# A trunk kernel: recurrence without a state product in each first chunk, scores in quadrants, zero rows stored early, an output block with four operand sets

## The chip, the cores and the metric

The kernel runs on one core of a Trainium2 chip. The metric is the device time of one execution in microseconds; three runs of the kernel before are given, and one further execution was profiled.

## The reference, cut to what matters

One layer of a hybrid trunk on 128 context and 512 latent tokens of width 2048. Its third token mixer is a bidirectional RWKV-7 recurrence with 16 heads of 64:

```
def wkv_scan(r, w, k, v, a, b, s0, reverse):
    def step(S, xs):
        sa = einsum('bhvk,bhk->bhv', S, a_t)
        S = S * w_t + sa[..., None] * b_t + v_t[..., None] * k_t
        return S, einsum('bhvk,bhk->bhv', S, r_t)
...
o = outs[0] + outs[1]
o = ((o - mu) * rsqrt(var + GN_EPS)) * rw_ln_w + rw_ln_b
o = (o + bonus) * gate
```

Context scans start from a zero state, so the first chunk of each has no state to multiply with; latent scans start from a given state. After it come an output projection, a router and 16 experts whose results are added up by token, into rows that must be zero before.

## The kernel before, in words

Everything is float32. The program is a row of blocks with a barrier between them. Three matter here.

**`block_rwkv` (the recurrence, from L1068).** The 640 tokens are cut into 10 chunks of 64 (NCK; the first NCP = 2 are context). A unit u is one pair of heads in one direction, 16 in all; the two heads sit on partitions 0 to 63 and 64 to 127, and `heads` (L1373) issues one product for each. The order of work is written out by hand: `plan(u)` (L1086) lists the jobs of a unit with "slots" between them, and `timeline(u)` (L1115) puts the steps of two chains into the slots: the second five chunks of unit u-2 (old) and the first five of unit u-1 (new). Each engine walks the same list and takes what is its own, so PE, ScalarE (ACT), VectorE (DVE) and POOL each work in that order. In the trace a product in float32 is two records.

A unit begins with the jobs "w" and "a" of the next unit (decays, L1399: row halves by column halves of the array), then five jobs "sc" of two chunks (L1408): b and k of a chunk against its a and r, each for two heads, 8 products of 64 by 64 by 128 into one of four rotating PSUM banks (rw_rot). DVE multiplies each bank by a mask into rw_sc (L1590). Between the first and the second stands "scan", DVE's running sum for the next unit (L1610), which waits for POOL's `shift` (L1281). POOL's `start` (L1314) makes rw_tt from the first five chunks' scores, then from the last five's; DVE turns it into rw_tm (L1582), and PE starts the inversion jobs "x" and "d", five levels for each half.

A chain's step has three stages. "pw" (L1435) puts products of scores, of tokens and of the state rw_st into rw_zo and rw_wu, ScalarE scales the state (L1535) and copies rw_wu out; "u" multiplies by the inverse; "z" finishes the step, and DVE makes the next state (L1654; L1652 where the latent part begins). At a chain's first step DVE clears the state by a memset in the place of "pw" (L1641), and PE's state products wait for that:

```
if i == 0 and s == "pw":
    nc.vector.memset(st[:, k, :], 0.0).then_inc(s_ready[k], 1)
    dve.wait_ge(spread, 3 * v + 1)
```

POOL makes the constants at the start, 79 instructions chained one after another (MADE); DVE waits for the last before its first instruction, and ScalarE for DVE's.

**`block_rwkv_output` (the output block, from L1692).** Per head pair p, SP loads r, k, o and v (4 of 320 KB) into one of NB = 3 sets; PE forms mean, bonus, variance and gate products, POOL r times k, ScalarE the square, Ln and Exp, DVE centres and scales. Variance and what follows are one pair behind the mean. SP stores the pair and waits for the store to land before it loads pair p+3 (L1745). Ahead of the stores of pairs 2, 3 and 4 it issues three 1 MB slabs of the output projection's weights. POOL clears an 8 KB per partition tile and stores it five times to the experts' sum rows, one after each of the bonus products 2 to 6 (L1778).

**`block_output_and_middle`** is the output projection; its first product needs 1 MB of rows (L1916) which SP loads when the output block has ended.

Of the kernel before, what the change touches and what calls it, by code (L numbers as in the profile page):

```python
# [20 lines left out]
P = 128  # L21
D = 2048
# [1045 lines left out]
def block_rwkv(nc, z_d, kk_d, par_d, w2, a2, state, ident_d, o_raw_d, state_out):  # L1068
# [17 lines left out]
    def plan(u):  # L1086
# [17 lines left out]
        return [i for i in items if i is not None and i not in skip]  # L1104

# [32 lines left out]
    with ExitStack() as ctx:  # L1138
# [31 lines left out]
        osum = sb("osum", [P, T])  # L1170
        rot = ctx.enter_context(nc.psum_tensor("rw_rot", [P, R, 512], F32))
# [15 lines left out]
        MADE = 79  # L1187
# [8 lines left out]
        def _(sp):  # L1196
# [25 lines left out]
            load(0)  # L1222
            for q in range(NPAIR):
# [15 lines left out]
            sp.wait_ge(fo_out, 16 * 2 * NPAIR + 1)  # L1239

        @block.gpsimd
        def _(pool):
            ch = Chain(pool, tinit)
            ch.link(nc.gpsimd.memset(halves[:], 0.5))
# [69 lines left out]
            def start(u, b):  # L1314

                n = MADE + 3 * (2 * u + b)
                pool.wait_ge(dve_ev, RANK[G["sc", (BC * b + BC - 1) // 2, u]])
# [44 lines left out]
        def _(pe):  # L1362
# [16 lines left out]
            def run_job(key):  # L1379
                kind, b, u = key[0], key[1], key[-1]  # L1380
                g = G[key]
                bank = rot[:, g % R]
                before = [JOBS[g - R]] if g >= R else []
                if kind == "x":
                    lv = key[2]
                    pe.wait_ge(turned, 10 * u + 2 * lv + b + 1)
                elif kind == "d":
                    before.append(("x", b, key[2], u))
# [19 lines left out]
                elif kind == "sc":  # L1408
# [3 lines left out]
                    for i in range(2):  # L1412
                        c = 2 * b + i
                        for j in range(2):
                            mm = heads(bank[:, (2 * i + j) * P:(2 * i + j + 1) * P], bk[:, u % 2, j * NCK + c, :],
                                       aq[:, u % 4, c].rearrange("p i t -> p (i t)"), True, True)
# [10 lines left out]
            def stage(v, i, s):  # L1427
# [7 lines left out]
                if s == "pw":  # L1435
                    if i == 0:
                        emptied([("bk", 2, v), ("vt", 1, v - v % 2), ("sc", NCK // 2 - 1, v)])
                    pe.wait_ge(s_ready[k], q + (i > 0))
# [34 lines left out]
        def _(act):  # L1473
# [27 lines left out]
            def halve(u, dst, c0, c1, other):  # L1501

                act.wait_ge(dve_ev, RANK[G["sc", (c1 - 1) // 2, u]])
# [22 lines left out]
            def stage(v, i, s):  # L1526
# [3 lines left out]
                if s == "pw":  # L1530
                    if i + 1 < NCK:
                        e = (ec if i == NCP - 1 else ecp)[:, v % 4, c:c + 1]
                        act.wait_ge(spread, 3 * v + 1)
                        act.wait_ge(s_ready[k], q + 1)
# [11 lines left out]
                else:  # L1546
                    act.wait_ge(z_done[k], q + 1)
                    if i + 1 < NCK:
                        act.wait_ge(s_ready[k], q + 2)
# [26 lines left out]
        def _(dve):  # L1576
# [7 lines left out]
            def empty(key):  # L1584
# [4 lines left out]
                if kind == "sc":  # L1589
                    nc.vector.tensor_tensor(sc[:, u % NS, 2 * b:2 * b + 2].rearrange("p c i n -> p (c i) n"), bank.rearrange("p (i n) -> p i n", n=2 * CK),  # L1590
                                            mask[:, d:d + 1, :].to_broadcast([P, 4, 2 * CK]), ALU.mult).then_inc(dve_ev, 1)
                    return
# [42 lines left out]
            def stage(v, i, s):  # L1635
# [4 lines left out]
                if i == 0 and s == "pw":  # L1640
                    nc.vector.memset(st[:, k, :], 0.0).then_inc(s_ready[k], 1)  # L1641
                    dve.wait_ge(spread, 3 * v + 1)
                if s != "z":
                    return
                if i + 1 == NCK:
                    return
                dve.wait_ge(z_done[k], q + 1)
                z, old = zo[:, k, 0:DH], ste[:, k, :]
                if i == NCP - 1:
                    nx = ORDER[k][i + 1]  # L1650
                    nc.vector.scalar_tensor_tensor(fs[:, k, :], z, ec[:, r, c:c + 1], old, ALU.mult, ALU.add)
                    nc.vector.tensor_tensor(st[:, k, :], s0[:, r, :], ec[:, r, nx:nx + 1].to_broadcast([P, DH]), ALU.mult).then_inc(s_ready[k], 1)  # L1652
                else:
# [38 lines left out]
def block_rwkv_output(nc, z_d, o_raw_d, par_d, g2, w_out, ring, res_in, ring_in, o_d, ffn_d, mod_d, gains, cst_d):  # L1692
# [5 lines left out]
    H, NB = T // 2, 3  # L1698
    with ExitStack() as ctx:
# [3 lines left out]
        def sem(name):  # L1703
            return nc.alloc_semaphore("ro_" + name)
# [8 lines left out]
        zero, zeroed, zero_out = sb("zero", [P, D]), sem("zeroed"), sem("zeroout")  # L1713
# [11 lines left out]
        def _(sp):  # L1725
# [4 lines left out]
            def weights(p):  # L1730
                sp.dma_start(w_res[:, p, :], w_out[0, p * P:(p + 1) * P, :]).then_inc(res_in, 16)
                for n in range(2 * p, 2 * p + 2):
                    load_w_out(sp, w_out, w_ring, ring_in, n, RES)

            sp.dma_start(par[:], par_d).then_inc(once, 16)
            sp.dma_start(sx[:], z_d[ZX + 1]).then_inc(once, 16)
            sp.dma_start(g2s[:], g2[0]).then_inc(once, 16)
            for p in range(NB):
                load(p)
            for p in range(NPAIR):  # L1740
                if 2 <= p < 2 + RES:
                    weights(p - 2)
                sp.wait_ge(done, p + 1)
                sp.dma_start(o_d[8 + p], o[:, p % NB, :]).then_inc(out, 16)
                if p + NB < NPAIR:  # L1745
                    sp.wait_ge(out, 16 * (p + 1))
                    load(p + NB)
# [717 lines left out]
```

## Time and profile before

| what | us |
|---|---|
| median of 3 runs (lowest, highest) | 3256.4 (3242.61, 3261.71) |
| profiled execution | 3255.5 |
| its span | 3253.8 |
| recurrence, from the span's start | 1031.3 to 1676.5 |
| output block, to the first product of the projection | 1676.5 to 1799.8 |

Rows give times from the span's start. Engines are PE (matmul), PEld (weight load), DVE, ACT, POOL; SPq is the queue on which SP issues DMAs. "[2.68 <-X]" means that the engine stood idle for 2.68 us until X let it go. PEclk is the granted TensorE clock as a share of full speed.

### The profile page before, as it was taken

The page shows a single profiled execution, that of the slowest core. Times are in us where ns is not written, and L with a number is a line of the kernel's source. Part 1 is how long each engine was busy: PE and PEld are TensorE (multiplying, and loading weights), DVE is VectorE, ACT ScalarE, POOL GpSimd, SP SyncE. Part 2 cuts the span into 40 slices and gives each one's busy share as a digit, 9 for nine tenths or more (in the row PEclk, how much of TensorE's full clock was granted, in tenths as well). Part 3 has the DMA queues.
Part 4 walks back from the last instruction along what each step waited for, and adds up shares of the span by engine and source line. Part 5 has one row for each costly group of instructions (what it writes and reads, how often), then busy time and mean ns, then how long its engine had stood idle before and what let it go on. Part 6 is the DMA issues. An engine that isn't in the chain of part 4 may idle for free. (4 is left out here: it accounts for less than half of the span.)

```text
span 3253.8 us, 66031 instructions
## 1 busy us (share of the span) xinstructions
PE 2811.8 (86%) x28705; PEld 1648.3 (51%) x28705; DVE 1365.9 (42%) x2290; ACT 562.0 (17%) x1462; POOL 429.1 (13%) x523
## 2 busy tenths in 40 slices
PE   5799899999676788888864899959999899999993
PEld 1466677667354788888842345423333233323330
DVE  1677668667333566666632111332223222322223
ACT  2100000000323244444433011100000000000002
POOL 0100000000045434443321000000000000000000
PEclk8899999999778699999977999979999999999996
DMA  9567555553353000001026787859999999999997
GB/s 411 197 199 221 173 192 179 211 200 140 119 132 94 21 23 27 27 30 45 9 102 258 278 302 283 357 195 389 390 412 409 358 411 411 410 407 397 410 418 299
DMA packets 224650, 776.44 MB, mean 239 GB/s; under 512 B 55362, under 2 KB 119577, under 8 KB 155826
## 3 DMA queue, kind: packets, MB, share of 16 engines
q1 hardware_dynamic: 212818, 712.28, 57.0%
q0 software_dynamic: 11248, 60.87, 6.3%
q8 instruction: 174, 2.85, 0.4%
q14 instruction: 42, 0.34, 0.0%
q10 hardware_dynamic: 368, 0.10, 0.0%
HBM read 711.00 MB, written 62.18 MB: 238 GB/s over the span
## 5 line engine op out<-in xcount | busy, mean ns | idle before, releaser
L2199 PE MATMUL ex_ps<-experts_ring,ex_xe 128*32 128x512 f32 (+1 forms) x4608 | 676.9, 601 | 48.7 <-DMA experts_ring<-in_w_up 27.6
L2201 PE MATMUL ex_ps<-experts_ring,ex_xe 128*32 128x512 f32 (+1 forms) x1536 | 676.4, 601 | 0.0
L2199 PEld LDWEIGHTS ex_ps<-experts_ring,ex_xe 128*32 128x32 f32 (+1 forms) x4608 | 214.2, 107 | 496.4 <-issue 479.0
L476 DVE SCALAR_TENSOR_TENSOR pj_macc<-pj_mring,head_cond_t,pj_macc 128x1024 f32<-128x1024 f32 x240 | 297.0, 1279 | 183.2 <-DMA pj_mring<-in_w_ada 183.2
L2214 PE MATMUL ex_ps<-experts_ring,ex_hidt 128*32 128x512 f32 (+1 forms) x2304 | 335.3, 596 | 6.9 <-DVE ex_hidt L2281 6.9
L2216 PE MATMUL ex_ps<-experts_ring,ex_hidt 128*32 128x512 f32 (+1 forms) x768 | 334.8, 596 | 0.0
L549 PE MATMUL pj_ps<-head_hT,head_ring_in 128*128 128x320 f32 x1104 | 312.5, 436 | 6.6 <-DVE head_hT L449 4.2
L1997 PE MATMUL om_ps<-experts_ring,om_ot 128*128 128x512 f32 x640 | 287.8, 611 | 11.1 <-DMA om_ot<-scratch_o 11.1
L2303 DVE SCALAR_TENSOR_TENSOR ex_hid<-ex_hid,ex_gcol,ex_ps 80x512 f32<-80x512 f32 x16 | 11.9, 743 | 593.6 <-ACT ex_hid L2246 593.6
L549 PEld LDWEIGHTS pj_ps<-head_hT,head_ring_in 128*128 128x128 f32 x1104 | 210.9, 191 | 96.7 <-DVE head_hT L449 6.5
L2214 PEld LDWEIGHTS ex_ps<-experts_ring,ex_hidt 128*32 128x32 f32 (+1 forms) x2304 | 107.5, 106 | 225.7 <-issue 217.8
L549 PE MATMUL pj_ps<-pj_t,pj_s 128*128 128x320 f32 x736 | 211.2, 441 | 6.6 <-DVE pj_t L455 6.6
L1997 PEld LDWEIGHTS om_ps<-experts_ring,om_ot 128*128 128x128 f32 x640 | 124.7, 197 | 167.1 <-issue 155.0
L549 PEld LDWEIGHTS pj_ps<-pj_t,pj_s 128*128 128x128 f32 x736 | 141.6, 194 | 73.0 <-issue 10.9
L2201 PEld LDWEIGHTS ex_ps<-experts_ring,ex_xe 128*32 128x32 f32 (+1 forms) x1536 | 162.7, 107 | 0.0
L2168 POOL DMA_INDIRECT scratch_ffn<-ex_y,experts_tok x16 | 23.0, 1438 | 995.1 <-ACT ex_y L2257 995.1
L2281 DVE STREAM_TRANSPOSE ex_xe<-experts_h2t 32x512 f32<-32x512 f32 x192 | 134.7, 702 | 16.5 <-PEq L1874 8.3
L2246 ACT ACTIVATE ex_hid<-ex_ps 80x512 f32<-80x512 f32 x32 | 17.3, 589 | 675.7 <-PE ex_ps L2201 675.7
L434 ACT COPY pj_stage<-pj_ps 128x320 f32<-128x320 f32 x23 | 9.8, 427 | 684.8 <-PE pj_ps L549 684.8
L1376 PE MATMUL rw_rot<-rw_tt,rw_xm 64*64 64x32 f32 x3200 | 122.1, 222 | 2.9 <-DVE rw_xm L1597 1.4
L1376 PE MATMUL rw_rot<-rw_tm,rw_near 64*64 64x32 f32 x2560 | 98.2, 222 | 22.8 <-DVE rw_tm L1582 22.8
L1376 PEld LDWEIGHTS rw_rot<-rw_tt,rw_xm 64*64 64x64 f32 x3200 | 112.0, 140 | 6.5 <-DVE rw_xm L1597 6.4
(365 smaller groups left out, 4081.7 us busy)
## 6 DMA issues: line engine op xcount, KB each, us to landing
experts_ring<-in_w_gate SPq DMA_DIRECT2D x128, 1024.0 KB, 20.7
experts_ring<-in_w_up SPq DMA_DIRECT2D x128, 1024.0 KB, 22.6
experts_ring<-in_w_down SPq DMA_DIRECT2D x128, 1024.0 KB, 21.1
experts_ring<-in_w_out SPq DMA_DIRECT2D x68, 1024.0 KB, 6.6
pj_mring<-in_w_ada SPq DMA_DIRECT2D x64, 1024.0 KB, 9.3
head_ring_in<-in_w_in SPq DMA_DIRECT2D x23, 2048.0 KB, 7.8
ada_ring<-in_w_ada SPq DMA_DIRECT2D x16, 2048.0 KB, 19.5
scratch_z<-pj_stage POOLq DMA_DIRECT2D x19, 640.0 KB, 8.2
```

The source lines that it names most:

```text
L476: a = nc.vector.scalar_tensor_tensor(acc, w, scalar, acc, ALU.mult, ALU.add)
L549: mm = pe.matmul(bank(name, b)[:, 0:TH], a[:, k, :], h[:, k, :], start=(k == 0), stop=(k == KH - 1))
L1376: mm = pe.matmul(out[rows], lhs[rows], rhs[rows], start=start, stop=stop, **kw)
L1997: mm = pe.matmul(ps[:, banks(t) + h, :], ot[:, t % 2, k, :], w[:, h * 512:(h + 1) * 512], start=(k == 0), stop=(k == KD - 1))
L2168: pool.indirect_dma_start(out=ffn_rows, out_offset=bass.IndirectOffsetOnAxis(ap=tok[:, e:e + 1], axis=0), in_=y[:], in_offset=None, comput ...
L2199: pe.matmul(ps[rows, bank, :], xe[:, k, rows], cols, start=(k == 0), stop=(k == KD - 1))
L2201: mm = pe.matmul(ps[96:96 + rows.stop - rows.start, bank, :], xe[:, k, rows], up[:, g1], start=(k == 0), stop=(k == KD - 1))
L2214: pe.matmul(ps[rows, 3 + c, :], hidt[:, k, rows], w[:, c * 512:(c + 1) * 512], start=(k == 0), stop=(k == 7))
L2216: mm = pe.matmul(ps[96:96 + rows.stop - rows.start, 3 + c, :], hidt[:, k, rows], w[:, 3 * 512:4 * 512], start=(k == 0), stop=(k == 7))
L2246: nc.scalar.activation(hid[0:M, h * 512:(h + 1) * 512], ps[0:M, 2 * h, :], ACT.Silu).then_inc(silu_done, 1)
L2281: tr = nc.vector.transpose(dst[32 * q:32 * q + 32, :, 32 * g:32 * g + 32], src(g, q))
L2303: nc.vector.scalar_tensor_tensor(half, half, gcol[:], up1[:] if h else ps[0:M, 1, :], ALU.mult, ALU.mult).then_inc(hid_done, 1)
```

## The change

In the recurrence:

- The first chunk of a chain has no memset, no state products and no scaled state; the new state is z times the decays. Counts of state events start at 0 for it (`ready`).
- Scores of b and k go to two banks: b's with input and output on the same partition half, k's crossed (input rows 0 to 63 to output rows 64 to 127, and the reverse). A job has four chunks, so there are three, each with two evictions: "sc" one mask product of 128 partitions, "sk" two of 64 partitions that move the halves back. Slots and waits follow.
- The zero tile is cleared first in POOL's chain, and SP stores it five times after the first loads.

In the output block: NB = 4; pair 0 is loaded before the gate weights; one weight slab is issued per pair, nine in all; the wait for a store has moved behind it, to the next pair; POOL has no zero rows.

```
@@ plan
-        items = [w0, a0, w1, a1, "slot", ("sc", 0, u), "scan", "slot"]
-        for b in (1, 2):
-            items += [("sc", b, u), "slot", "slot"]
-        items += [("sc", 3, u), "half0", "slot", "slot", "turn0", ("sc", 4, u), "slot", ("x", 0, 0, u), "slot", "half1", fill[0][0], "slot"]
+        items = [w0, a0, w1, a1, "slot", ("sc", 0, u), ("sk", 0, u), "scan", "slot", "slot", "slot"]
+        items += [("sc", 1, u), ("sk", 1, u), "half0", "slot", "slot", ("sc", 2, u), ("sk", 2, u), "turn0", "slot", "slot", ("x", 0, 0, u), "slot"]
+        items += ["half1", fill[0][0], "slot"]
@@ SP and POOL at the start
+            sp.wait_ge(tinit, 1)
+            for t in range(NT):
+                sp.dma_start(ffn_d[t], zero[:]).then_inc(zero_out, 16)
+            ch.link(nc.gpsimd.memset(zero[:], 0.0))
@@ PE, scores
+                    cross = rot[:, (g + 1) % R]
+                    for i, c in enumerate(scored(b)):
+                        at, last = slice(i * 2 * CK, (i + 1) * 2 * CK), c == scored(b)[-1]
+                        rhs = aq[:, u % 4, c].rearrange("p i t -> p (i t)")
+                        mm = heads(bank[:, at], bk[:, u % 2, c, :], rhs, True, True)
+                        if last:
+                            mm.then_inc(job, 1)
+                        for h, rows in enumerate(HEADS):
+                            mm = pe.matmul(cross[HEADS[1 - h], at], bk[rows, u % 2, NCK + c, :], rhs[rows], start=True, stop=True)
@@ PE, stage pw
-                    heads(wv, sc[:, n, c, 1, 0:CK], vk, True, False)
-                    pe.wait_ge(s_ready[k], q + 1)
-                    heads(wv, aq[:, v % 4, c, 0, :], st[:, k, :], False, True).then_inc(w_done[k], 1)
-                    heads(ov, st[:, k, :], aq[:, v % 4, c, 1, :], False, False, skip_group_check=True)
+                    mm = heads(wv, sc[:, n, c, 1, 0:CK], vk, True, i == 0)
+                    if i:
+                        mm = heads(wv, aq[:, v % 4, c, 0, :], st[:, k, :], False, True)
+                        heads(ov, st[:, k, :], aq[:, v % 4, c, 1, :], False, False, skip_group_check=True)
+                    mm.then_inc(w_done[k], 1)
@@ DVE, evictions of "sc" and "sk"
+                    if kind == "sc":
+                        nc.vector.tensor_tensor(sc[:, u % NS, c0:c0 + m, 0, :], src, keep, ALU.mult).then_inc(dve_ev, 1)
+                        return
+                    for h, rows in enumerate(HEADS):
+                        a = nc.vector.tensor_tensor(sc[rows, u % NS, c0:c0 + m, 1, :], src[HEADS[1 - h]], keep[HEADS[1 - h]], ALU.mult)
+                    a.then_inc(dve_ev, 1)
@@ DVE, stage
-                if i == 0 and s == "pw":
-                    nc.vector.memset(st[:, k, :], 0.0).then_inc(s_ready[k], 1)
-                    dve.wait_ge(spread, 3 * v + 1)
+                if i == 0:
+                    dve.wait_ge(spread, 3 * v + 1)
...
+                elif i == 0:
+                    nc.vector.tensor_tensor(st[:, k, :], z, ecp[:, r, c:c + 1].to_broadcast([P, DH]), ALU.mult).then_inc(s_ready[k], 1)
@@ the output block, SP
             sp.dma_start(par[:], par_d).then_inc(once, 16)
             sp.dma_start(sx[:], z_d[ZX + 1]).then_inc(once, 16)
+            load(0)
             sp.dma_start(g2s[:], g2[0]).then_inc(once, 16)
-            for p in range(NB):
+            for p in range(1, NB):
                 load(p)
             for p in range(NPAIR):
-                if 2 <= p < 2 + RES:
-                    weights(p - 2)
+                if p:
+                    sp.wait_ge(out, 16 * p)
+                    if p - 1 + NB < NPAIR:
+                        load(p - 1 + NB)
+                weights(p)
                 sp.wait_ge(done, p + 1)
                 sp.dma_start(o_d[8 + p], o[:, p % NB, :]).then_inc(out, 16)
-                if p + NB < NPAIR:
-                    sp.wait_ge(out, 16 * (p + 1))
-                    load(p + NB)
+            weights(NPAIR)
```

## Rows read from the trace of the kernel before

**Rows 1.** Windows: us, PE, PEld, DVE, ACT, POOL busy (x), PEclk, DMA share, GB/s.

```profile
1031.30:1676.50 645.20, 529.36 (x14656) 502.52 (x14656) 368.29 (x832) 256.98 (x945) 264.19 (x343) 0.91 0.09 27
1676.50:1799.80 123.30, 51.43 (x128) 31.33 (x128) 37.09 (x58) 40.69 (x42) 25.82 (x29) 0.69 0.68 247
```

**Rows 2.** Waits, 1110 to 1600 us: us in total, times, longest.

```profile
PE rw_wu L1376 <- DVE rw_st L1641: 35.8, 13, 2.9
```

**Rows 3.** Timeline of one unit: start us, us, engine, line, operation, count, [idle before].

```profile
1284.88 1.25 PE L1399 MATMUL rw_rot<-rw_xwa,rw_wa 64*64 64x320 f32 x14
...
1286.54 1.04 PE L1376 MATMUL rw_rot<-rw_aq,rw_bk 64*64 64x128 f32 x16
...
1288.99 1.49 DVE L1610 TENSOR_TENSOR_SCAN rw_cs<-rw_reset,rw_sg 128x640 f32<-128x640 f32 x1 [0.67 <-POOL rw_sg L1281]
...
1290.61 0.33 PE L1376 MATMUL rw_wu<-rw_st,rw_aq 64*64 64x64 f32 x4 [2.68 <-DVE rw_st L1641]
...
1293.86 0.86 POOL L1319 TENSOR_TENSOR rw_part<-rw_sc,rw_kept 128x320 f32<-128x320 f32 x1 [4.91 <-DVE rw_sc L1590]
...
1295.95 0.34 DVE L1582 STREAM_TRANSPOSE rw_tm<-rw_tt 128x160 f32<-128x160 f32 x1 [0.83 <-POOL rw_tt L1323]
...
1296.54 0.75 PE L1376 MATMUL rw_rot<-rw_tm,rw_near 64*64 64x32 f32 x20
...
1299.93 0.77 PE L1376 MATMUL rw_rot<-rw_tm,rw_near 64*64 64x32 f32 x20 [1.32 <-DVE rw_tm L1582]
```

**Rows 4.** Windows view, columns as in rows 1: a stretch after a long stall.

```profile
1326.40:1330.00 3.60, 3.59 (x46) 3.60 (x47) 0.69 (x1) 0.88 (x4) 0.00 (x0) 0.55 0.15 36
```

**Rows 5.** Timeline of PE: the slow score job of two units.

```profile
1149.17 1.93 PE L1376 MATMUL rw_rot<-rw_aq,rw_bk 64*64 64x128 f32 x16
...
1541.43 1.93 PE L1376 MATMUL rw_rot<-rw_aq,rw_bk 64*64 64x128 f32 x16
```

**Rows 6.** Waits in the output block, 1676 to 1800 us.

```profile
POOL ro_bo L1756 <- DMA ro_v<-scratch_z: 73.2, 7, 17.0
```

**Rows 7.** Timeline of SP's DMA issues in the output block.

```profile
1700.98 0.32 SPq L1744 DMA_DIRECT2D scratch_o<-ro_o  x1
...
1709.33 0.32 SPq L1744 DMA_DIRECT2D scratch_o<-ro_o  x1
...
1734.16 0.60 SPq L1744 DMA_DIRECT2D scratch_o<-ro_o  x1
...
1749.23 0.33 SPq L1728 DMA_DIRECT2D ro_r<-scratch_z  x1
```

**Rows 8.** Timeline of DVE in the same stretch.

```profile
1706.64 0.82 DVE L1858 TENSOR_TENSOR ro_o<-ro_o,ro_rs 128x640 f32<-128x640 f32 x1 [4.22 <-ACT ro_rs L1830]
```

**Rows 9.** Tile views: duration ns min/median/max, first and last start us, forms.

```profile
L1590 DVE TENSOR_TENSOR rw_sc<-rw_rot,rw_mask x80: 652/692/692, 1075.5 to 1616.4; 128x512 f32<-128x512 f32 x80
...
L2281 DVE STREAM_TRANSPOSE ex_xe<-experts_h2t x192: 692/702/706, 2150.7 to 3103.2; 32x512 f32<-32x512 f32 x192
...
L1652 DVE TENSOR_TENSOR rw_st<-rw_s,rw_ec x16: 215/1350/1356, 1123.0 to 1645.0; 128x64 f32<-128x64 f32 x16
```

**Rows 10.** Timelines: the start of the recurrence, and the zero rows of now.

```profile
1057.89 0.17 DVE L1631 TENSOR_SCALAR rw_pp<-rw_par 128x9 f32<-128x9 f32 x1 [31.61 <-POOL rw_kept L1274]
...
1681.44 1.82 POOL L1763 MEMSET ro_zero<- 128x2048 f32 x1
```

**Rows 11.** Timelines: the two ends of the output block.

```profile
1682.11 2.47 DVE L1844 TENSOR_SCALAR ro_rk_w<-ro_sum_w,ro_par 128x128 f32<-128x128 f32 x8 [3.89 <-DMA ro_g2s<-in_rw_g]
1686.46 1.41 PE L1787 MATMUL ro_mean<-ro_o,ro_mean_w 128*128 128x320 f32 x2 [15.95 <-DMA ro_v<-scratch_z]
...
1785.66 0.88 DVE L1861 SCALAR_TENSOR_TENSOR ro_o<-ro_o,ro_par,ro_gate 128x640 f32<-128x640 f32 x1
...
1789.82 0.88 DVE L1861 SCALAR_TENSOR_TENSOR ro_o<-ro_o,ro_par,ro_gate 128x640 f32<-128x640 f32 x1
...
1799.84 30.70 PE L1997 MATMUL om_ps<-experts_ring,om_ot 128*128 128x512 f32 x66 [11.13 <-DMA om_ot<-scratch_o]
```

More of the change, by code:

```diff
@@ L1065, in _, with block_rwkv @@
             take_out(NPAIRS - 1)
-def block_rwkv(nc, z_d, kk_d, par_d, w2, a2, state, ident_d, o_raw_d, state_out):
+def block_rwkv(nc, z_d, kk_d, par_d, w2, a2, state, ident_d, o_raw_d, state_out, ffn_d):
     LAM = 0.5 * float(np.exp(-0.5))
@@ L1104, in plan, with scored @@
         return [i for i in items if i is not None and i not in skip]
+    def scored(b):
+        return range(4 * b, min(4 * b + 4, NCK))
     def chain(v, i0, i1):
@@ L1170, in block_rwkv @@
         osum = sb("osum", [P, T])
+        zero, zero_out = sb("zero", [P, D]), sem("zeroout")
         rot = ctx.enter_context(nc.psum_tensor("rw_rot", [P, R, 512], F32))
@@ L1186, in block_rwkv, with ready @@
         NLOAD, NLOADW = 4 * 16, 6 * 16
-        MADE = 79
+        MADE = 80
+        def ready(v, i):
+            return v // 2 * (NCK - 1) + i
         def c3(t):
@@ L1239, in _ @@
             sp.wait_ge(fo_out, 16 * 2 * NPAIR + 1)
+            sp.wait_ge(zero_out, 16 * NT)
         @block.gpsimd
@@ L1383, in run_job @@
                 before = [JOBS[g - R]] if g >= R else []
+                if kind == "sc" and g + 1 >= R:
+                    before.append(JOBS[g + 1 - R])
                 if kind == "x":
@@ L1436, in stage @@
                     if i == 0:
-                        emptied([("bk", 2, v), ("vt", 1, v - v % 2), ("sc", NCK // 2 - 1, v)])
-                    pe.wait_ge(s_ready[k], q + (i > 0))
+                        emptied([("bk", 2, v), ("vt", 1, v - v % 2), ("sk", 2, v)])
+                    if i:
+                        pe.wait_ge(s_ready[k], ready(v, i))
                     pe.wait_ge(o_ev[k], q + 1)
@@ L1530, in stage @@
                 if s == "pw":
-                    if i + 1 < NCK:
+                    if 0 < i < NCK - 1:
                         e = (ec if i == NCP - 1 else ecp)[:, v % 4, c:c + 1]
                         act.wait_ge(spread, 3 * v + 1)
-                        act.wait_ge(s_ready[k], q + 1)
+                        act.wait_ge(s_ready[k], ready(v, i))
                         nc.scalar.activation(ste[:, k, :], st[:, k, :], ACT.Copy, scale=e)
@@ L1548, in stage @@
                     if i + 1 < NCK:
-                        act.wait_ge(s_ready[k], q + 2)
+                        act.wait_ge(s_ready[k], ready(v, i + 1))
                     if i == 0 and v // 2:
@@ L1697, in block_rwkv_output @@
     PARTS = (2, 4, 5)
-    H, NB = T // 2, 3
+    H, NB = T // 2, 4
     with ExitStack() as ctx:
@@ L1728, in load, with weights @@
                     sp.dma_start(dst[:, p % NB, :], src).then_inc(loads[p % NB], 16)
[L1730 to L1733, printed above, removed]
+            def weights(i):
+                if i < RES:
+                    sp.dma_start(w_res[:, i, :], w_out[0, i * P:(i + 1) * P, :]).then_inc(res_in, 16)
+                else:
+                    load_w_out(sp, w_out, w_ring, ring_in, i - RES, RES)
             sp.dma_start(par[:], par_d).then_inc(once, 16)
             sp.dma_start(sx[:], z_d[ZX + 1]).then_inc(once, 16)
+            load(0)
             sp.dma_start(g2s[:], g2[0]).then_inc(once, 16)
-            for p in range(NB):
+            for p in range(1, NB):
                 load(p)
             for p in range(NPAIR):
-                if 2 <= p < 2 + RES:
-                    weights(p - 2)
+                if p:
[3 more added lines that the diff above has]
+                weights(p)
                 sp.wait_ge(done, p + 1)
                 sp.dma_start(o_d[8 + p], o[:, p % NB, :]).then_inc(out, 16)
-                if p + NB < NPAIR:
-                    sp.wait_ge(out, 16 * (p + 1))
-                    load(p + NB)
+            weights(NPAIR)
             sp.wait_ge(out, 16 * NPAIR)
@@ L1762, in _ @@
                     pool.dma_start(mr[:, cnd, i, :], mod_d[cnd, m * D:(m + 1) * D].rearrange("(k p) -> k p", p=P)).then_inc(crow_in, 16)
-            nc.gpsimd.memset(zero[:], 0.0).then_inc(zeroed, 1)
             bonus_terms(0)
@@ L2412, in trunk_mixers @@
     block_rwkv(nc, s["z"], s["kk"], s["par"], a["rw_w2"], a["rw_a2"], a["state_wkv"].rearrange(states), s["ident"],
-               s["o_raw"], a["new_state_wkv"].rearrange(states))
+               s["o_raw"], a["new_state_wkv"].rearrange(states), s["ffn"])
 def trunk_experts(nc, a, s):
```

28 lines of the change are left out of this document (11 added, 17 removed).

## The prediction

> **What bounds the kernel now.** I read the busy time by stage first [rows 1]. Two stages hold what the change touches. The recurrence takes 645 us with TensorE (PE) busy for 529 and DMA at a 0.09 share. The output block takes 123 us with no engine busy for half of it and DMA at 0.68. What follows, the projection and the experts, keeps its code; only the projection's first load has something new ahead of it.
>
> In the recurrence PE works in issue order, so only its waits can go. The list of waits has one large one: 13 times, 35.8 us in all, the product with the state waits for the DVE memset of that state [rows 2]. The timeline of one unit shows why [rows 3]: DVE evicts scores, then waits for POOL's shift, then scans for 1.49 us, and the memset stands behind the scan; PE stands 2.68 us. Second in the same rows PE waits 1.32 us for the second turned half (rw_tm) before the second "x" job. In nearly every other unit the stall also costs clock: after the longest, 2.9 us, the granted clock is 0.55 for 3.6 us, and a score job takes 1.93 instead of 1.04 us [rows 2 to 5]. I counted six such units, the first and the last shown [rows 5].
>
> In the output block the load of the next pair is what PE and POOL wait for (POOL 73.2 us in seven waits) [rows 6]. The queue shows the loop [rows 7]: a pair's store is issued behind 4 loads and 3 MB of weights (1734.16), its landing releases the next loads at 1749.23, 15.1 us later. With data at hand a pair takes 1709.33 - 1700.98 = 8.35 us, set by DVE waiting 4.22 us for ScalarE's square, log, exponential and their table loads, then three DVE operations [rows 7, 8].
>
> **The change, part by part: the recurrence.** I take as zero the start of the first score job in the unit of [rows 3] (1286.54) and follow PE and DVE to the start of the second "x" job, which now comes 13.39 later; beyond it the line is unchanged.
>
> Removed: per unit the memset, one scaling on ScalarE, and four state products (8 records). Three groups of the first chunk's step (12 records) stay and now run ahead of the scores: 20 records take 0.77 [rows 3], at most 0.04 each, so 0.4.
>
> Scores: 80 records as before, in three jobs instead of five. A job of 16 takes 1.04 now, 0.065 a record. For quadrants the nearest row is the decay job, which has all four at work: 14 records of 320 columns in 1.25, or 0.089, and 0.036 for 128 columns [rows 3]. A job of four chunks (32 records) then takes 32 x 0.036 = 1.15 at most; I take 1.05, and the first eviction starts at 0.4 + 1.05 + 0.05 = 1.5.
>
> DVE then has that eviction (0.69) and the two crossed halves. No row shows an eviction of 64 partitions shifted by 64. Below: half of 0.69, if cost followed partitions; above: as much more as the slow form of the 128x64 state product has over its fastest, 1.35 - 0.215 = 1.13 [rows 9]. I take 0.69 each, since 32 partitions of 512 elements cost 0.70 and 128 partitions of 512 cost 0.69 [rows 9]: length sets it. So, on the scale: scores 2.2, crossed 3.6, scan 5.1 (POOL was ready at 2.45), old chain's state 5.4, second scores 6.1, crossed 7.5, new chain's state 7.8, third scores (two chunks, 0.4) 8.2, crossed 9.0, first turn 9.35. POOL's start chain, 2.09 from its first operation to the turn [rows 3], runs from 6.1 to 8.2, in cover. The first "x" job starts at 9.4 against 10.0: the front becomes bound by DVE, which evicts for 5.3 instead of 3.5 us, and PE waits for the two states, some 2.0 and 1.2 us, where it waited for the memset. What is late no more is POOL's second start chain: it follows the first directly and ends at 10.3. The second "x" job then waits for PE's own "x" job (0.7), a product (0.15), 32 turning records (1.1) and another product (0.15), and for DVE's state (0.3) and turn (0.35) after them: about 12.1. Gain 1.3 where the clock was whole. In the six others the front of before loses 0.2 of longer stall and 0.45 x 3.6 = 1.6 of clock more [rows 2, 4]; the new waits are shorter than the 2.68 that kept its clock, so I give 1.8 back there: 3.1. Sum: 7 x 1.3 + 6 x 3.1 = 28. Units 1 and 15 have no such stall: nothing. Unit 0 has no chain to gain from and pays part of DVE's 1.8: 1.2.
>
> The first chunk's state becomes a product of a PSUM operand and a broadcast column: nothing if it is as fast as 0.215, 1.1 a unit if it takes the slow form of the state product [rows 9]. I take nothing, since that row has both operands in SBUF. The Trainium skill, SBUF — State Buffer (Practical consequences), says that a DVE instruction with two SBUF inputs contends with a reading GpSimd and one with a single SBUF input doesn't; by it the term stays nothing, with contention here too the 28 would be 14.
>
> Zero rows: the 1.82 us memset now heads POOL's chain of 80, and DVE waited 31.6 us for the last link of it [rows 10], so the recurrence starts 1.9 later. The five stores move from POOL's queue (where each issue followed a bonus product, off the path) to SP's, after 18 loads there; SP's wait for the memset is long met. They delay only the second unit pair's weights, and the DMA share of 0.09 covers their 5 MB. Other moved waits: PE's score jobs want two banks free (the third wants the first's evictions, done at 3.6, and is issued after 6); DVE's wait for POOL's decay pairs moves to the end of the first step, met earlier. Both nothing. Recurrence: 28 - 1.2 - 1.9 = 25 gained.
>
> **The output block.** Four operand sets, one weight slab per pair instead of three in pairs 2 to 4, and 5 MB of zeros less. Loads of pair p+3 go out when store p-1 lands, ahead of one slab. A round of DMA is 1.25 + 1.0 + 0.31 MB; at the stage's 247 GB/s for 0.68 of the engines [rows 1], 363 for all, that is 7.4 us, and, as the store's landing and the next load's first packet stand in series with it, some 10 at worst (an estimate) against 8.35 of compute. That drift, 1.65 a round over the four rounds that still load, is 6.6, less than the one round (8.35) that the fourth set gives. So I expect 8.35 a pair. Start: the gate weights now follow pair 0's loads, and DVE's 2.47 us of bonus weights wait for them; they waited to 1682.11 before and PE started at 1686.46 [rows 11]. Pair 0's 1.25 MB ahead of them take 3.6 at 363 GB/s, so they land near 1685.7 and PE starts at 1688.5: 2.1 lost. First pair done 1700.98 + 2.1 = 1703.1; six rounds 50.1; the last one 4.15 (1790.70 - 1786.54) [rows 11]: 1757.3 against 1790.70, 33.4 gained. A slab takes 2.9 at that rate: the last store queues behind one (I take 2.4 later), and the ninth stands ahead of the projection's first load, which PE awaits 11.1 us [rows 11], with what is left of it then (1.0). Output block: 33.4 - 3.4 = 30.
>
> **Sum.** The profiled execution took 3255.5 (span 3253.8), 0.9 below the median of 3256.4. 3255.5 - 25 - 30 = 3200.5; I say 3200.
>
> **The rivals.**
> *Quadrants don't overlap*: then a four-chunk job takes 32 x 0.065 = 2.1, and DVE's row of work starts 1.0 later in 13 units: 13 back, 3213. Against it stands the decay job of [rows 3]. In a sentence apart: the Trainium skill, TensorEngine Tiling (Gotcha 1: PSUM Pressure), says that different row tiles cannot access one PSUM bank at the same time, and here both row tiles write each score bank; the decay job has one row tile a bank. No row can settle it here: the score job of before has both row tiles in one bank too, but never four quadrants. Chance 0.12.
> *DVE takes the recurrence's gain*: its 1.8 a unit and states late behind evictions leave nothing of the 28: 3228. For it: DVE is the bound of the new front. 0.13.
> *The output block turns DMA-bound*: 10 us a round, 10 more in all: 3210. 0.12.
> *PE is let loose*: if DVE clears faster than I order it, the front is PE's own work: 13.39 less the waits of 2.68 and 1.32 and 80 x (0.065 - 0.036) = 2.3, plus 0.4, is 7.5. Then 7 x 5.9 + 6 x 7.7 = 88 instead of 28: 3140. 0.06.
> *Slower*: the shifted halves take the slow form, 1.13 more each [rows 9]; six a unit in a front bound by DVE: 6 x 1.13 x 15 = 102, 3302. It decides from 0.61 a half on, where the 55 are eaten. Against it: the halves have one SBUF operand, the slow row has two. 0.04.
> *The change doesn't bite*: nothing of it is conditional; the zero stores alone could be hidden anyway, which costs me nothing.
>
> **How the numbers follow.** My forecast has 0.53. The range from 3163 (half of the way to PE let loose, or halves at less than 0.69 and a whole clock everywhere) to 3229 takes in the first three rivals. A measurement here tells 0.5%, 16 us. Faster by more: all cases but the slower one and the worst of the mixed ones, 0.91; same 0.05; slower 0.04.
>
> **What would show it.** Right: no wait of the state product for a memset; the score jobs of 32 records near 1.0 us; crossed evictions of 0.69; recurrence near 620 us; rounds of 8.35 in the output block and its waits for ro_v gone, projection starting near 1745. Wrong: a crossed half above 1 us, a wait of PE for states longer than 2 us with a fallen clock, rounds of 10.

## The result, and the profile after

The changed kernel takes 3233.9 us (median of 7 runs, 3224.5 to 3249.3), the kernel before 3257.9 over its 7 runs: ratio 0.9934, 95% interval 0.9911 to 0.9957. That is 24 us gained where 56 were forecast, and outside the forecast's range. The profiled execution took 3234.8 (span 3233.1) against 3255.5. Two executions far above the others of their kernels (5935.1 us with the first wait filled, 3843.8 with the states first) are in none of the medians below.

First the stages, as in [rows 1] (us, PE, PEld, DVE, ACT, POOL busy with their counts, PEclk, DMA share, GB/s): recurrence, output block and all the rest of the changed kernel, then the recurrence of the kernel before, cut in the same way.

```profile
1060.00:1688.70 628.70, 534.43 (x14512) 502.72 (x14512) 377.17 (x880) 253.64 (x929) 243.20 (x265) 0.84 0.08 25
1688.70:1784.60 95.90, 47.51 (x129) 28.45 (x129) 35.65 (x58) 40.66 (x42) 21.16 (x23) 0.73 0.76 261
1784.60:3233.00 1448.40, 1326.90 (x10103) 489.82 (x10103) 362.26 (x589) 143.85 (x231) 45.78 (x46) 0.95 0.92 366
```

```profile
1060.00:1676.50 616.50, 525.85 (x14636) 500.77 (x14630) 367.96 (x830) 254.59 (x941) 242.73 (x264) 0.93 0.08 25
```

The output block went from 123.3 to 95.9: 27.4 gained. The recurrence did not get shorter but longer, and the column to look at is the granted clock: 0.84, where it was 0.93 before. From POOL's first constant (1031.27 before, 1031.91 after) to the output block's first issue (1676.52, 1688.67) it takes 656.8 instead of 645.2, 11.5 more. The stages behind, whose code is the same, took 5.5 less here (1448.5); in the experiments they took from 1447 to 1467, so I do not count that as an effect of the change.

The waits of PE in the recurrence, 1100 to 1600 us (us in total, times, longest), beside [rows 2]:

```profile
PE rw_zo L1389 <- DVE rw_st L1685: 26.9, 13, 2.3
PE rw_rot L1389 <- DVE rw_tm L1605: 12.6, 21, 1.6
PE rw_zo L1389 <- DVE rw_st L1683: 11.7, 10, 2.4
```

The wait for a memset is gone, as the change says. In its place stand two: for the old chain's state (L1685) and for the new chain's first one (L1683). 26.9 + 11.7 is 38.6, no less than the 35.8 they replace. One unit's front on DVE (start us, us, engine, line, operation, [idle before]) shows why, and can be laid beside [rows 3]:

```profile
1296.54 0.69 DVE L1617 TENSOR_TENSOR rw_sc<-rw_rot,rw_mask 128x512 f32<-128x512 f32 x1 [2.69 <-PE rw_rot L1389]
1297.26 1.39 DVE L1620 TENSOR_TENSOR rw_sc<-rw_rot,rw_mask 64x512 f32<-64x512 f32 x2
1298.68 1.49 DVE L1640 TENSOR_TENSOR_SCAN rw_cs<-rw_reset,rw_sg 128x640 f32<-128x640 f32 x1
1300.09 0.26 DVE L1685 SCALAR_TENSOR_TENSOR rw_st<-rw_zo,rw_ecp,rw_ste 128x64 f32<-128x64 f32 x1
...
1300.98 1.39 DVE L1620 TENSOR_TENSOR rw_sc<-rw_rot,rw_mask 64x512 f32<-64x512 f32 x2
1302.40 0.23 DVE L1683 TENSOR_TENSOR rw_st<-rw_zo,rw_ecp 128x64 f32<-128x64 f32 x1
```

Each state stands behind a pair of crossed evictions, the first one behind the scan as well. PE's clock through the same unit (us, PE busy, PEclk, DMA share, GB/s):

```profile
1296.00:1298.00 2.00, 1.80 (x64) 1.00 0.04 8
1298.00:1300.00 2.00, 0.50 (x20) 1.00 0.00 0
1300.00:1302.00 2.00, 1.25 (x36) 1.00 0.00 0
1302.00:1304.00 2.00, 1.02 (x19) 0.51 0.00 0
1304.00:1308.00 4.00, 3.97 (x75) 0.50 0.02 4
1308.00:1312.00 4.00, 3.40 (x64) 0.50 0.02 4
1312.00:1316.00 4.00, 4.00 (x86) 0.54 0.01 4
1316.00:1320.00 4.00, 4.00 (x146) 1.00 0.03 6
```

PE is busy for 1.75 of the four microseconds from 1298 on, then the granted clock is at 0.50, the lower of its two levels (1.2 GHz), for some 13 us, though PE is busy again from 1304 on. Four rows of PE show the two waits, and what the lower level costs the job of 32 transposing records (1.10 in the preceding unit, 1.92 here):

```profile
1276.48 1.10 PE L1389 MATMUL rw_rot<-rw_eye,rw_bk 64*64 64x64 f32 x32
...
1300.75 0.33 PE L1389 MATMUL rw_zo<-rw_vtok,rw_bktok 64*64 64x64 f32 x4 [2.25 <-DVE rw_st L1685]
...
1303.02 0.48 PE L1389 MATMUL rw_zo<-rw_vtok,rw_bktok 64*64 64x64 f32 x4 [0.97 <-DVE rw_st L1683]
...
1312.28 1.92 PE L1389 MATMUL rw_rot<-rw_eye,rw_bk 64*64 64x64 f32 x32
```

The clock falls about where the second wait begins (1303.02 - 0.97), so the first one is enough for a fall. The next unit shows that too. There the clock falls after a first wait of 1.98, PE comes so late to the second state that it does not wait for it, and the clock is back after some 3.5 us (the wait, then the windows as above):

```profile
1339.46 0.40 PE L1389 MATMUL rw_zo<-rw_vtok,rw_bktok 64*64 64x64 f32 x4 [1.98 <-DVE rw_st L1685]
```

```profile
1339.50:1343.00 3.50, 3.34 (x60) 0.51 0.10 22
1343.00:1347.00 4.00, 3.21 (x102) 1.00 0.02 4
```

So units alternate, from one scan to the next, between about 32.8 (one wait, a short fall) and 38.7 (two waits, a long one). With the clock at 1.00 (the first wait filled, below) the same units take 32.8 and 33.9: it is the long falls that cost, 4.8 us each. The mean over the last ten units is 35.8, and before it was 35.8 too. What was gained in the front is given back behind it. The 11.5 lost lie at the ends: 2.0 of later start, 7.3 in the first five scan-to-scan times, where the clock is lower too (0.76 against 0.84 before), 2.1 behind the last one.

In the output block SP's queue, one row per store and per first load of a pair (as in [rows 7]):

```profile
1715.05 0.32 SPq L1779 DMA_DIRECT2D scratch_o<-ro_o  x1
1717.21 0.32 SPq L1758 DMA_DIRECT2D ro_r<-scratch_z  x1
...
1740.32 0.43 SPq L1779 DMA_DIRECT2D scratch_o<-ro_o  x1
1748.28 0.32 SPq L1758 DMA_DIRECT2D ro_r<-scratch_z  x1
...
1750.55 0.43 SPq L1779 DMA_DIRECT2D scratch_o<-ro_o  x1
```

The first store releases the next load after 2.2 us, the fourth after 8.0: it is issued right behind four loads and a slab, and lands behind them. So loads follow each other at 10.0, 10.8 and 10.2 us (1717.21, 1727.24, 1738.05, 1748.28), the stores at 8.35 only while the fourth operand set lasts.

### The profile page after: what moved, and what is told of

Read it like the earlier page. It is cut to its first block and busy times, and to the rows that moved or that the text cites. A ratio compares the mean times of both kernels' runs of the same rounds, so it can differ in the third digit from the quotient of the medians.

```text
span 3233.1 us, 65726 instructions
## 1 busy us (share of the span) xinstructions
PE 2815.7 (87%) x28577; PEld 1638.3 (51%) x28577; DVE 1373.2 (42%) x2338; ACT 559.4 (17%) x1446; POOL 426.4 (13%) x518
## 5 line engine op out<-in xcount | busy, mean ns | idle before, releaser
L1389 PE MATMUL rw_rot<-rw_tt,rw_xm 64*64 64x32 f32 x3200 | 129.5, 228 | 1.1 <-issue 0.2
L1389 PE MATMUL rw_rot<-rw_tm,rw_near 64*64 64x32 f32 x2560 | 106.8, 231 | 17.9 <-DVE rw_tm L1605 17.6
L1389 PEld LDWEIGHTS rw_rot<-rw_tt,rw_xm 64*64 64x64 f32 x3200 | 120.7, 149 | 2.6 <-DVE rw_xm L1627 2.0
```

Source lines behind the costliest of these rows:

```text
L1389: mm = pe.matmul(out[rows], lhs[rows], rhs[rows], start=start, stop=stop, **kw)
```

## The experiments

The theory: the recurrence works as planned, and the granted clock takes the gain back, because PE now waits twice in one front. The rivals: DVE's longer row is simply the bound; one part of the change (state or quadrants) does the harm by itself; the recurrence does save time, and it is lost again further on.

In the table the recurrence is from the first scan to the output block's first issue, the unit is the mean of the last ten scan-to-scan times, the clock that of 1160 to 1560 us; these three come from the one profiled execution of each run, the time is the median of its runs, the ratio that to the runs of before on the same chip.

| kernel | time, us | ratio, 95% | recurrence | unit | clock |
|---|---|---|---|---|---|
| before | 3257.9 | | 615.2 | 35.8 | 0.98 |
| changed | 3233.9 | 0.9934 (0.9911 to 0.9957) | 624.7 | 35.8 | 0.89 |
| block alone | 3235.5 | 0.9931 (0.9903 to 0.9958) | 616.2 | 35.8 | 0.97 |
| quadrants only | 3220.8 | 0.9900 (0.9864 to 0.9935) | 615.7 | 35.2 | 0.92 |
| state only | 3196.6 | 0.9817 (0.9764 to 0.9870) | 582.9 | 33.2 | 0.98 |
| both waits filled | 3213.7 | 0.9858 (0.9807 to 0.9909) | 597.6 | 33.8 | 1.00 |
| filled, fitted | 3197.4 | 0.9834 (0.9786 to 0.9882) | 590.7 | 33.5 | 1.00 |
| first wait filled | 3199.3 | 0.9851 (0.9807 to 0.9895) | 581.1 | 33.3 | 1.00 |
| second wait filled | 3207.9 | 0.9882 (0.9844 to 0.9921) | 591.6 | 33.6 | 0.98 |
| scan late | 3192.2 | 0.9814 (0.9755 to 0.9874) | 572.6 | 32.5 | 0.99 |
| states first | 3181.4 | 0.9772 (0.9722 to 0.9822) | 573.9 | 32.4 | 0.98 |
| state only, scan late | 3179.2 | 0.9760 (0.9719 to 0.9800) | 570.8 | 32.4 | 0.99 |
| that, and output block | 3172.3 | 0.9765 (0.9730 to 0.9799) | 572.7 | 32.4 | 0.99 |
| urgent first, and output block | 3175.4 | 0.9766 (0.9729 to 0.9802) | 570.2 | 32.3 | 0.99 |

**The block alone.** In the changed kernel, scores, plan and state are put back:

```
-items = [w0, a0, w1, a1, "slot", ("sc", 0, u), ("sk", 0, u), "scan", "slot", "slot", "slot"]
+items = [w0, a0, w1, a1, "slot", ("sc", 0, u), "scan", "slot"]
+for b in (1, 2):
+    items += [("sc", b, u), "slot", "slot"]
...
+if i == 0 and s == "pw":
+    nc.vector.memset(st[:, k, :], 0.0).then_inc(s_ready[k], 1)
```

> Zero rows and output block as changed; scores by twos, five jobs, memset and state products of the first chunk as before. Theory (the recurrence gives back more than it saves, so the whole gain is the output block's): the recurrence loses only the 2.6 us of the later start, the output block keeps its 27, so about 3224 to 3230, no slower than the whole change (3233.9). Rival (the recurrence does save time and the output block's gain is lost later): 3245 or more.

Measured 3235.5 over ten runs, above both of the theory's numbers and level with the whole change. In the trace the recurrence is 8.5 shorter than in the changed kernel and the stages behind it 10.2 longer (1458.7), so the difference of 8.5 cannot be seen in the whole time. What follows: in the time the recurrence's change brings nothing that can be told, and the output block with the zero rows brings all of the 24.

**Both waits filled with useless work.** Nothing of the schedule is touched; PE makes products that nobody reads while it would wait:

```
+def filler(u, k, n):
+    for i in range(n):
+        heads(wu[:, k, 256:384], bk[:, u % 2, 0, :], aq[:, u % 4, 0].rearrange("p i t -> p (i t)"),
+              True, True, skip_group_check=True)
...
+if 2 <= u < NU and item[1:] == (u - 2, BC + 1, "pw"):
+    filler(u, u % 2, FILL[0])
+if 2 <= u < NU and item[1:] == (u - 1, 1, "pw"):
+    filler(u, 1 - u % 2, FILL[1])
```

> The changed kernel, and PE does useless products (28 records of 64x128 ahead of the old chain's second step, 12 ahead of the new chain's) in the place where it waits for the two states; DVE's row of work is untouched. Theory (the recurrence's gain is given back by the granted clock that falls in these waits): the clock stays at 1.00 through the fronts, a unit takes about 32 instead of 35.8 us, 13 x 3.7 = 48 less: about 3186, in spite of more work. Rival (DVE's longer row is simply the bound): no stage gets shorter, 3230 to 3245.

Measured 3213.7: 20 less, with the clock whole, but not the 48. One front on PE and the stretch 1160 to 1560 (columns as in the clock table above) show the rest:

```profile
1323.09 3.23 PE L1390 MATMUL rw_wu<-rw_aq,rw_bk 64*64 64x128 f32 x56
...
1327.17 1.48 PE L1390 MATMUL rw_wu<-rw_aq,rw_bk 64*64 64x128 f32 x24
```

```profile
1160.00:1560.00 400.00, 386.46 (x11701) 1.00 0.10 31
```

A product leaves two records, so 28 and 12 of them ran 3.2 and 1.5 us in waits of 2.25 and 0.97: some 1.5 us too long in every unit. Fitted to the waits:

```
-FILL = (14, 6)
+FILL = (9, 2)
```

> The changed kernel with fewer useless products in PE's two waits: 18 of 64x128 per first wait and 4 per second, where the filler run had 28 and 12, which took 3.07 and 1.3 us and ran past the waits by some 1.5 us a unit. Theory (clock): the granted clock stays at 1.00 and the overrun goes: 14 x 1.5 = 21 less than the filler run, 3188 to 3197. Rival (the clock needs PE busy without a gap, so that any shorter filler loses it): 3213 to 3235.

Measured 3197.4, recurrence 590.7 against 624.7. The clock from 1160 to 1560, in the changed kernel and here:

```profile
1160.00:1560.00 400.00, 355.00 (x10124) 0.89 0.10 31
```

```profile
1160.00:1560.00 400.00, 373.13 (x11394) 1.00 0.10 31
```

DVE's row is the same as in the changed kernel, and PE does more work: the 34 us of the recurrence are the clock's. That DVE's length is the bound falls with this run.

**One wait filled.** The same products in the first wait alone (FILL = (9, 0)), and in the second alone (FILL = (0, 4)):

> The changed kernel with useless products (18 of 64x128) in PE's first wait of the front alone; the second wait, about 1 us, is left. Theory (two waits close together cost the clock, neither alone): the granted clock stays near 1.00, as with both filled, 3190 to 3205. Rival (any of the waits lets the clock fall): 3215 or more.

> The changed kernel with useless products (8 of 64x128) in PE's second wait alone; the first, 2.25 us, is left, which is shorter than the 2.68 that kept its clock in the kernel before. Theory (the pair does it): the clock stays whole in most units, 3195 to 3210. Rival (the first wait alone is enough for the clock to fall): 3218 to 3235.

Both times came out as the theory said. PE's waits and the clock (1160 to 1560) of the first, then of the second:

```profile
PE rw_zo L1390 <- DVE rw_st L1693: 11.9, 11, 2.4
```

```profile
1160.00:1560.00 400.00, 369.76 (x11350) 1.00 0.10 31
```

```profile
PE rw_zo L1390 <- DVE rw_st L1695: 27.0, 14, 2.3
```

```profile
1160.00:1560.00 400.00, 360.32 (x11036) 0.98 0.10 31
```

The second wait alone, 1.1 us on average, costs no clock. The first alone, 27.0 / 14 = 1.9, still lets the clock fall, in some of the units and for a short time, here until about 1357 (the wait, then windows):

```profile
1353.72 0.42 PE L1390 MATMUL rw_zo<-rw_vtok,rw_bktok 64*64 64x64 f32 x4 [2.14 <-DVE rw_st L1695]
```

```profile
1354.00:1357.00 3.00, 3.00 (x49) 0.50 0.02 5
1357.00:1361.00 4.00, 3.37 (x106) 0.97 0.02 4
```

That makes 0.98 over the stretch, as in the kernel before, where the one wait for a state was 2.75 (35.8 in 13). So the first wait lets the clock fall, and the second, just behind it, makes the fall long: the long falls and the 0.89 go when either is filled. How long and how close two waits must be is not shown: the kernel before waits a second time, 1.3 us some eight later [rows 3], and keeps 0.98, and the runs below have two waits of 1.0 and 0.7 at 0.99 (scan late) and two like the changed kernel's at 0.92 (quadrants only).

**The scan moved.** It goes where DVE waits for PE, behind the first d eviction:

```
-("sk", 0, u), "scan", "slot", "slot", "slot"]
+("sk", 0, u), "slot", "slot", "slot"]
...
-("d", 0, 0, u), "slot", fill[0][1], ("d", 1, 0, u)
+("d", 0, 0, u), "scan", "slot", fill[0][1], ("d", 1, 0, u)
```

> The changed kernel with one thing moved: the scan goes from behind the first crossed evictions to behind the first d eviction, where DVE waits for PE. DVE's total is the same. Theory (waits for the states, and the clock with them): the wait for the old chain's state falls from 2.25 to about 0.6, the clock stays whole in most units, and the front is up to 1.5 shorter: 13 x (3.7 to 5.2) = 48 to 68 less, 3166 to 3186. Rival (DVE's total of work sets the unit): within 5 of the changed kernel, or slower by POOL starting its part later.

Measured 3192.2, 6 above the expected range, recurrence 572.6, 52 shorter than the changed kernel's. PE's waits:

```profile
PE rw_zo L1389 <- DVE rw_st L1683: 13.8, 14, 1.3
PE rw_zo L1389 <- DVE rw_st L1685: 11.6, 16, 1.2
```

The wait for the old chain's state is 0.7 instead of 2.1, the clock 0.99. POOL, which needs the scan, waited for ScalarE for 152.6 us in the changed kernel between 1100 and 1600; here it waits 41.4 for ScalarE and 84.8 for the scan, so it pays with time in which it stood idle anyway.

**Each part of the recurrence alone.** Quadrants with memset and state products kept, then the state removed with scores by twos (five jobs, the old plan); both have the new output block:

> Of the recurrence's change only the scores in quadrants; the first chunk keeps its memset, its state products and its scaling; zero rows and output block as changed. In the changed order the memset stands ahead of the first score eviction on DVE, so it is out of the way anyhow. Theory (DVE's longer row ahead of the two states does the harm, the state's removal adds next to nothing once the order is changed): within 8 of the whole change, 3226 to 3242. Rival (the removal of the state is what the recurrence's change brings, and brings it here too): 3255 or more.

> Of the recurrence's change only the first chunk without a state (no memset, no state products); scores by twos in five jobs as before; zero rows and output block as changed. Theory: the long wait for the memset goes and no eviction row of 1.39 stands ahead of the states; PE still waits 1 to 1.5 us for the old chain's state behind the scan, with a whole clock: 1 to 3 a unit less than with the block alone, 3185 to 3212. Rival (the wait only moves to the next state behind the scan, the clock falls there too): within 6 of the kernel with the block alone.

PE's waits and the clock of the quadrants alone, then of the state alone:

```profile
PE rw_zo L1389 <- DVE rw_st L1682: 43.7, 25, 2.4
```

```profile
1160.00:1560.00 400.00, 355.69 (x10474) 0.92 0.10 31
```

```profile
PE rw_rot L1390 <- DVE rw_tm L1600: 20.1, 17, 1.3
PE rw_zo L1390 <- DVE rw_st L1673: 14.6, 14, 1.2
```

```profile
1160.00:1560.00 400.00, 369.98 (x10901) 0.98 0.10 31
```

The parts do not add. Without the state the recurrence is 33 us shorter than with the block alone (582.9 against 616.2): one wait of 1.0 for a state is left, and one of 1.2 for the second turned half, and the clock holds. Quadrants alone change nothing (615.7); their waits, 43.7 in 25, are much like the changed kernel's 38.6 in 23, and the clock is at 0.92. Both together are 8.5 longer than neither in the profiled executions; in the times (3233.9 and 3235.5) that does not show. The expectation for the quadrants, within 8 of the whole change, was 5 off on the fast side. The eight records of state products that stay may do a little of what the filler does; no run tests that.

**Towards a better order.** With the scan late, each state is put ahead of the crossed evictions, and the first turn ahead of the last ones:

```
-("sc", 0, u), ("sk", 0, u), "scan", "slot", "slot", "slot"]
-("sc", 1, u), ("sk", 1, u), "half0", "slot", "slot", ("sc", 2, u), ("sk", 2, u), "turn0", "slot"
+("sc", 0, u), "slot", "slot", "slot", ("sk", 0, u)]
+("sc", 1, u), "slot", ("sk", 1, u), "half0", "slot", ("sc", 2, u), "turn0", ("sk", 2, u), "slot"
```

> The changed kernel with the scan moved as in the run with the late scan, and on DVE each chain's state ahead of the crossed evictions that stood before it, the first turn ahead of the last crossed ones; PE's order is the changed one. Theory (PE's waits for the states): these waits fall below 0.5 us, the second x job starts about 7.7 instead of 9.0 us after the first score eviction; 13 x 1.3 = 17 less than with the late scan alone, about 3175. Rival (the front is not what sets the unit once the clock is whole): as with the late scan, 3187 to 3197.

Measured 3181.4, and a recurrence of 573.9, no shorter than with the scan late. The waits for the states did fall, to 5.7 and 2.0 us in all, but those for the turned halves rose from 15.3 to 20.7:

```profile
PE rw_rot L1389 <- DVE rw_tm L1605: 20.7, 31, 1.1
PE rw_zo L1389 <- DVE rw_st L1683: 5.7, 11, 0.5
PE rw_zo L1389 <- DVE rw_st L1685: 2.0, 2, 1.2
```

The second direct eviction still stands behind the first crossed pair, and the state now stands ahead of both, so it starts 2.8 instead of 2.4 us after the first. POOL's start chain waits for it (43.9 us in all instead of 35.9), and the second x job comes 8.7 after the first eviction, not 7.7. The scores by twos with the scan late:

> Only the first chunk without a state, scores by twos, and the scan moved as in the run with the late scan; zero rows and output block as changed. Theory: DVE has 3.45 instead of 5.4 us of score evictions, but PE's 160 records of scores at 0.065 take 5.2 instead of 3; with the scan out of the way the wait for the old chain's state (1.0) goes and the first turn comes earlier: 15 to 20 less than the run of the state alone, 3176 to 3182. Rival (PE's score jobs set this front): 3190 to 3197, and quadrants are then worth their difference to the late scan run.

Measured 3179.2, as the theory said. (The scores have 80 records, not 160; 80 at 0.065 are the 5.2 expected.) The kernel has no quadrants and is as fast as the best with them, so here they bring nothing that can be told. That PE's shorter jobs and DVE's longer evictions cancel is my reading; no run takes them apart. Two more runs change the output block as well:

```
-sp.dma_start(g2s[:], g2[0]).then_inc(once, 16)
+sp.dma_start(g2s[:], g2[0]).then_inc(g2_in, 16)
...
-if p:
+if p and p - 1 + NB < NPAIR:
     sp.wait_ge(out, 16 * p)
-    if p - 1 + NB < NPAIR:
-        load(p - 1 + NB)
-weights(p)
+    load(p - 1 + NB)
+for i in {NPAIR - 3: (5, 6, 7), NPAIR - 2: (8,), NPAIR - 1: ()}.get(p, (p,)):
+    weights(i)
```

> The state-only kernel with the late scan, and in the output block three things: DVE and ScalarE no longer wait for the gate weights, only PE's gate product does; a round that loads nothing no longer waits for a store; no weight slab is issued in the last round. Theory: the first mean starts when pair 0 has landed (3.3 earlier), the last store has no slab ahead of it and lands in some 2 instead of 6.1 us, the ninth slab no longer stands ahead of the projection's load (1): from the first issue of the block to the projection's first product 88 instead of 95.9 us, in all about 3171. Rival (the block is bound by DMA, so what starts earlier waits longer): 93 or more, 3176 to 3182.

> Quadrants and no first state, scan late, and on DVE the two direct score evictions and both states ahead of all crossed evictions, which nobody waits for in this unit but their banks; output block as in the run above. Theory: POOL's first start chain begins some 2 us after the first eviction starts instead of 3.4, the second x job at 7.5 instead of 8.7: 13 x 1.2 = 16 less than with the states first, and 8 less in the output block: about 3158. Rival (the unit is set elsewhere once the states are early, or the clock falls in the small waits that remain): 3170 to 3180.

In the second, jobs and banks are ordered sc0, sc1, sk0, sc2, sk1, sk2. Measured 3172.3 and 3175.4, which beats both kernels; between these two and the run ahead of them no difference can be told. The output block takes 90.1 in the first (1634.65 to 1724.72), between theory and rival: its first mean comes 8.25 us after the block's first issue instead of 12.5, and the last store releases the projection's load sooner, but the loads in between still wait for stores that queue behind them. The order with the urgent evictions first shortened the recurrence by 3.7 us (573.9 to 570.2) where 16 were expected, and the time is in its rival's range: with the clock held, a unit stays near 32.4 in each of the last five orders. What sets that floor is left open.

## Why the prediction was wrong

**The step that failed** is this one: "the new waits are shorter than the 2.68 that kept its clock, so I give 1.8 back there", and with it the whole clock that the other seven units' walk took for granted. The waits were priced one by one against one wait of before. Each is shorter, and each alone costs little or no clock (0.98 with only the first left, 1.00 with only the second). Together they take it to half for some 13 us in every other unit, 0.89 over the stretch. The term was 28 gained; the changed kernel's recurrence has none of it. That a wait below 2.68 keeps the clock was wrong too: it falls for some 3.5 us after waits of 1.98 (changed kernel) and 2.14 (second wait filled), though that costs little.

**The mechanism up to there was right.** On the prediction's scale (zero at 1262.07, in a unit that begins at a whole clock) the first x job starts at 9.65 and the second at 12.37; the walk said 9.4 and 12.1. The waits for the two states were to be 2.0 and 1.2; they are 1.98 to 2.25 and, in every other unit, about 1. With the clock held by filler the recurrence is 590.7. The prediction's own terms, 28 less and 1.2 more from the 615.2 of before, give 588.4, and the whole time of that run, 3197.4, is within 3 of the forecast. That close an agreement is partly luck: with the first wait alone filled, also at 1.00, the recurrence is 581.1, and with the longer filler 597.6. The gains of the three, 24.5, 34.1 and 17.6, lie about the 26.8 of those terms, so the schedule was read rightly in the main, and the price of the two waits in clock was missing.

**Smaller terms.** The crossed halves take 0.69, the product that makes the first chunk's result 0.23 (minimum, median and maximum in ns):

```profile
L1620 DVE TENSOR_TENSOR rw_sc<-rw_rot,rw_mask x96: 417/684/695, 1078.8 to 1628.8; 64x512 f32<-64x512 f32 x64, 64x256 f32<-64x256 f32 x32
```

```profile
L1683 DVE TENSOR_TENSOR rw_st<-rw_zo,rw_ecp x16: 200/225/226, 1115.7 to 1654.4; 128x64 f32<-128x64 f32 x16
```

Both as taken. All sixteen products of the first chunk stay within 0.23, where the state product of before with both operands in SBUF goes up to 1.35 [rows 9]. POOL was at work beside fourteen of them. The rule of the Trainium skill, SBUF — State Buffer (Practical consequences), by which one SBUF input leaves DVE free of contention with GpSimd, agrees with these sixteen rows. A score job of 32 records takes 1.1 (1.05 taken), from the first of these rows to the end of the last:

```profile
1334.11 0.33 PE L1389 MATMUL rw_rot<-rw_aq,rw_bk 64*64 64x128 f32 x2
...
1334.93 0.28 PE L1437 MATMUL rw_rot<-rw_aq,rw_bk 64*64 64x128 f32 x2
```

That is half of the 0.065 a record of before, so quadrants do overlap with both row tiles in each bank. The statement of the Trainium skill, TensorEngine Tiling (Gotcha 1: PSUM Pressure), that different row tiles cannot access one PSUM bank at the same time is not borne out by that duration. The zero rows cost 2.0 at the start (1.9 taken): POOL's constants to the first scan took 30.04 before, 32.02 after.

**Output block: 27.4 instead of 30.** First store 1.9 later in the block (2.1 taken), six rounds 51.3 (50.1), the last 5.55 (4.15), from the last store to the projection 3.5 more than before (3.4). The two rounds at the end are the miss: I put the drift of the loads at 1.65 a round at worst and four rounds of it inside the fourth set's slack; it is 2.0 (loads 10.0 to 10.8 apart), and against rounds of 8.35 the fifth and sixth stores are 2.1 and 2.4 late, the last one 2.6.

**Sum.** 3200.5, with 36.5 for the recurrence (25 gained foreseen, 11.5 lost), 2.6 for the output block, 0.6 for the stage ahead and 5.5 off for the stages behind, is 3234.8 before rounding, the profiled time.

**The rivals.** "DVE takes the recurrence's gain" has the nearest time, 3228, but not the cause: with DVE's row untouched, filler brings the gain back. "Wrong" was to be shown by "a wait of PE for states longer than 2 us with a fallen clock" and by rounds of 10; both are in the trace.

## What to carry to other kernels

When a change leaves TensorE several short waits close together, price them together, and price the clock after them: here two waits of 2.25 and 1 us cost as much as the whole saving, though either of them alone costs next to nothing, and two of 1.0 and 0.7 do too. To tell a lost clock from a real bound, fill the wait with useless products: if the kernel gets faster with more work, it was the clock. Before a wait is filled, look for work on the releasing engine that nobody needs yet, and move it behind; a scan moved by a few places brought more than quadrants.

## What the runs showed of the hardware that was not expected

Eighteen useless products in the first wait and four in the second, 2.13 and 0.60 us of work in the unit at 1318, shorten the kernel by 36 us (3233.9 to 3197.4). The granted clock falls to 0.51 in the stretch 1302 to 1304, after PE has been busy for 0.50 and 1.25 of two times 2 us, and stays at the lower level while PE is busy for 3.97 and 3.40 of 4 us, until about 1315. And two parts that save nothing and 33 us of the recurrence by themselves lose 8.5 of it together, in one profiled execution each.
